# Neighbourhood scores of two heads side by side in the array, and paired outputs of the own block, in an eight-core encoder trunk

## The chip, the cores and the metric

The kernel runs on all 8 cores of one Trainium2 chip, with the same program on each core and other tokens on each. The metric is device microseconds of the slowest core. The cores exchange nothing. TensorE is called PE here, VectorE DVE, ScalarE ACT, and SP is the queue that issues every DMA.

## The reference, cut to what matters

One layer of an encoder over 1024 tokens of width 1024: a modulated RMSNorm, a combined input projection, three token mixers side by side, gates, projections, an output projection, then a SwiGLU block.

```
def neighborhood_attention(q, k, v, rpb):          # 8 heads of 64
    qg = grid(q) * (NA_HEAD_DIM ** -0.5)
    ...
    s = jnp.einsum('bhrqd,bhrjkd->bhrqjk', qg, k_band).astype(jnp.float32) + bias.astype(jnp.float32)
    s = jnp.where(col_mask[:, None, :], s, NEG_INF)
    p = jax.nn.softmax(s.reshape(bsz, NA_HEADS, rows, GRID_W, wr * GRID_W), axis=-1)
    o = jnp.einsum('bhrqjk,bhrjkd->bhrqd', p, v_band)
def chunk_gated_linear_attention(q, k, v, log_a):  # GLA: 4 heads of 64, HGRN2: 4 heads of 128
    ...
    o = o_intra + jnp.moveaxis(o_inter, 0, 2)
def reference(...):
    ...
    merged = (g_na * (o_na @ w_proj_na[l]) + g_gla * (o_gla @ w_proj_gla[l])
              + g_hg * (o_hg @ w_proj_hgrn[l]))
    x = x + gate1 * (merged @ w_out[l])
    h = rmsnorm(x, norm2_w[l]) * (1.0 + scale2) + shift2
    ff = (jax.nn.silu(h @ w_ffn_gate[l]) * (h @ w_ffn_up[l])) @ w_ffn_down[l]
    x = x + gate2 * ff
```

## The kernel before, in words

Each core computes the output of one block of 128 tokens, its own block. The scans of the two linear mixers need states of the other blocks, so keys and values of all 1024 tokens are projected on every core; queries and gates are projected for the own block alone.

**The stream of pieces.** All weights come from memory as a stream of 1 MB pieces of 128x2048, each into one of 14 slots (`RAW`). A piece is split in two: ACT copies it rounded (`high_part`, L942, output `HI`), DVE subtracts that from the raw piece (`low_part`, L544, output `LO`), and PE multiplies three ways (`split_product`, L601: high by high, high by low, low by high; 24 matmuls for a piece of the own block). The pieces have numbers; those that matter here are 18 and 19 (queries of the neighbourhood attention), 20 to 23 (output gates), 24 to 35 (merge gates), 36 to 41 (projections of the three branches), 42 to 45 (output projection), 46 to 67 (FFN gate and up) and 68 to 78 (FFN down). A slot is loaded again once PE is done with the piece that lay in it; piece 37 and 38 go to slots that the attention gives back after its last product (SP waits for `pv_done`), and pieces 43 and 44 to slots of the bias.

**The order.** PE, ACT and DVE each walk the pieces in order, and each engine's instructions run in the order in which they are written. Small work is put behind pieces by tables: the own block's outputs (`outputs`, L760 to L762) behind piece 17, and the attention, step k = 0 to 9, behind pieces 20 to 29 (`NA_AT`, `NA_STEPS`). A step of `attend` on PE first makes the scores of head k (L775, two matmuls with 64 rows into `PG`), then turns the probabilities of head k-1 (five transposes L718 into `PM`), and at k = 3, 5, 7, 9 multiplies them with the values of a pair of heads (L785, into `PV`). DVE adds the bias and takes the maximum (L1509) and its negative (L1512), ACT takes the exponential (L1129), DVE divides by the sum (`normalise`, L1518 and L1519), PE turns, and ACT copies the result out of `PM` (L1111, `NPT`). Between the maximum and the division DVE does the low part of the piece of step k+2.

```
                for h, (tile, rows) in enumerate(HEADS):
                    to = PM[:, head_cols(h)]
                    pe.matmul(to, A[:, PLACE[h], :], VO[:, h // 4, (h % 4) * P:(h % 4 + 1) * P], start=True, stop=False)
                    pe.matmul(to, QD[0][rows, tile, :], SS[rows, tile, 0, :], start=False, stop=False)
                    last = pe.matmul(to, QD[1][rows, tile, :], SS[rows, tile, 1, :], start=False, stop=True)
```

Heads 0 to 3 of the outputs use all 128 rows of the array throughout; heads 4 to 7 use 128 rows for the first matmul and 64 for the other two, the even ones rows 0 to 63 and the odd ones rows 64 to 127.

**The way out.** When the last projection is merged, PE makes the four pieces of the output projection (L624) in two halves of the contraction; the second half waits for `MT`, which ACT copies (L1148) behind the high part of piece 47. DVE adds the residual (L1550 and L1553) behind the low parts of pieces 47 and 48. The FFN follows, where PE is busy until the last piece, and a short end (L1659 to L1669).

## Time and profile before

| | us |
|---|---|
| median of 3 runs | 566.37 (565.65 to 566.89) |
| the profiled execution | 566.37 |
| its span, slowest core (core 2) | 564.6 |
| spans of the 8 cores | 561.2 to 564.6 |
| PE busy in the span | 539.5 (96%) |
| DVE busy | 406.8 (72%) |
| ACT busy | 317.6 (56%) |
| mean granted clock of PE | 0.994 to 0.997 on every core |

Times inside the span count from its start. Besides the span the profiled execution holds 1.8 us (566.37 less 564.6). Busy shares are means over stages with different limits; a busy PE is a PE whose matmuls overlap one another, so how long a matmul holds up the next one is read from the starts of two that follow each other, not from its duration. On the timeline a row may join several instructions of a kind (x20), and the name in brackets behind a row is what ended the engine's idle time before it.

### The profile page before, as it was taken

Reading aid. Unit: us, or ns where it says so; the run is one execution under the profiler, and the core shown is the slowest. Engines: PE = TensorE matmul, PEld = TensorE weight load, DVE = VectorE, ACT = ScalarE, POOL = GpSimd, SP = SyncE. Lnnn points to the kernel's source line nnn. Section 1 sums busy time; section 2 is a strip of 40 time slices with the busy share of each in tenths; the row PEclk is TensorE's granted clock in tenths of the full one; section 3 lists DMA queues with packets and bytes.
Section 4 is the critical chain, followed back from the end, with each engine's and each line's share of the span. In section 5 each row is a group of like instructions: output and inputs, shape, how many; then the busy total and the mean of one; then the engine's idle time right before and its main releaser. Section 6 shows DMA issues by size and latency. Waiting matters only on the chain.

```text
span 564.6 us, 9273 instructions; the slowest of 8 cores (561.2 to 564.6 us)
## 1 busy us (share of the span) xinstructions
PE 539.5 (96%) x3700; PEld 472.9 (84%) x3700; DVE 406.8 (72%) x633; ACT 317.6 (56%) x412; POOL 15.2 (3%) x18
## 2 busy tenths in 40 slices
PE   4898999999999999999999999999999989999994
PEld 1287899888876898899999998877897879999883
DVE  3287756898776665688677864777689468999883
ACT  5543443433325552765645346876995368888851
POOL 0000000000000000001122100000000000000000
PEclk9999999999999999999999999999999989999998
DMA  8988895721340525506322229999999999999950
GB/s 230 337 254 251 243 287 184 227 80 50 111 145 6 164 99 154 215 5 179 131 75 75 75 87 262 332 308 327 302 319 315 338 308 345 336 334 302 340 181 37
DMA packets 21938, 117.88 MB, mean 209 GB/s; under 512 B 2168, under 2 KB 6664, under 8 KB 9096
## 3 DMA queue, kind: packets, MB, share of 16 engines
q1 hardware_dynamic: 21896, 117.30, 65.0%
q8 instruction: 29, 0.48, 0.4%
q14 instruction: 13, 0.11, 0.1%
HBM read 116.76 MB, written 0.53 MB: 208 GB/s over the span
## 4 chain that ended last, share of the span: by engine, by line
PE 76%; DMA 8%; DVE 6%; ACT 6%; issue 2%; SPq 1%; ACTq 0%; DVEq 0%
PE BANK L601 55%; PE PG L704 5%; DMA RAW<-in_stream 5%; DMA XT<-in_xt 3%; PE PG L731 2%; ACT HI L942 2%; PE PG L748 2%; PE PM L718 2%; PE BANK L660 1%; DVE LO L544 1%; DVE XT L1323 1%; PE BANK L678 1%; PE PG L775 1%; PE PG L797 1%; PE BANK L690 1%
## 5 line engine op out<-in xcount | busy, mean ns | idle before, releaser
L544 DVE TENSOR_TENSOR LO<-RAW,HI 128x2048 fp32r<-128x2048 f32 x72 | 162.0, 2258 | 19.6 <-ACT HI L942 18.3
L601 PE MATMUL BANK<-HI,HS 128*128 128x256 f32 x880 | 162.1, 286 | 1.6 <-DVE LO L544 1.2
L942 ACT ACTIVATE HI<-RAW 128x2048 fp32r<-128x2048 f32 x72 | 136.0, 1893 | 26.6 <-DMA RAW<-in_stream 16.6
L601 PEld LDWEIGHTS BANK<-HI,HS 128*128 128x128 f32 x880 | 137.0, 192 | 4.7 <-issue 2.4
L601 PE MATMUL BANK<-LO,HS 128*128 128x256 f32 x440 | 124.5, 283 | 0.0
L601 PE MATMUL BANK<-HS,HI 128*128 128x512 f32 (+1 forms) x384 | 110.8, 366 | 0.0
L601 PEld LDWEIGHTS BANK<-LO,HS 128*128 128x128 f32 x440 | 84.4, 192 | 0.0
L601 PEld LDWEIGHTS BANK<-HS,HI 128*128 128x128 f32 x384 | 69.7, 188 | 10.2 <-issue 0.2
L601 PE MATMUL BANK<-HS,LO 128*128 128x512 f32 (+1 forms) x192 | 69.7, 363 | 0.0
L1292 DVE CUSTOM_DVE_ANT_0 RAW<-RAW,CB 128x1024 f32<-128x1024 f32 x36 | 44.1, 1225 | 30.1 <-DMA RAW<-in_stream 29.1
L601 PE MATMUL BANK<-HI,H2H 128*128 128x256 f32 x168 | 48.7, 290 | 0.0
L601 PE MATMUL BANK<-LO,H2H 128*128 128x256 f32 x168 | 47.0, 279 | 0.0
L601 PE MATMUL BANK<-HI,H2L 128*128 128x256 f32 x168 | 46.9, 279 | 0.0
L601 PEld LDWEIGHTS BANK<-HS,LO 128*128 128x128 f32 x192 | 36.1, 188 | 4.7
L601 PEld LDWEIGHTS BANK<-HI,H2L 128*128 128x128 f32 x168 | 31.9, 190 | 0.0
L601 PEld LDWEIGHTS BANK<-HI,H2H 128*128 128x128 f32 x168 | 31.7, 189 | 0.0
L601 PEld LDWEIGHTS BANK<-LO,H2H 128*128 128x128 f32 x168 | 31.6, 188 | 0.0
L564 POOL TENSOR_TENSOR XB<-PXO 128x384 f32<-128x384 f32 x14 | 15.0, 1091 | 299.7 <-DVE QD L1463 263.9
L1033 ACT ACTIVATE FB<-BANK 128x512 f32<-128x512 f32 x8 | 4.8, 598 | 30.5 <-PE BANK L601 15.3
L1365 DVE TENSOR_TENSOR_SCAN PX<-FB,CK 128x128 f32<-128x128 f32 x42 | 17.9, 425 | 5.2 <-ACT FB L1103 3.8
L1014 ACT ACTIVATE V<-BANK 128x256 f32<-128x256 f32 x16 | 6.2, 385 | 23.9 <-PE BANK L601 19.2
L704 PE MATMUL PG<-HI,UH 128*128 128x512 f32 x44 | 17.7, 401 | 0.0
(273 smaller groups left out, 790.3 us busy)
## 6 DMA issues: line engine op xcount, KB each, us to landing
RAW<-in_stream SPq DMA_DIRECT2D x100, 1024.0 KB, 10.9
XT<-in_xt SPq DMA_DIRECT2D x4, 1024.0 KB, 13.6
BIAS<-in_bias SPq DMA_DIRECT2D x8, 320.0 KB, 10.1
RAW<-in_stream SPq DMA_DIRECT2D x2, 512.0 KB, 5.7
G<-gate_rows SPq DMA_DIRECT2D x2, 512.0 KB, 11.9
CSTG<-in_cst SPq DMA_DIRECT2D x1, 640.0 KB, 5.5
CB<-in_c SPq DMA_DIRECT2D x1, 512.0 KB, 4.5
XO<-in_xo SPq DMA_DIRECT2D x1, 512.0 KB, 12.6
```

What stands on the lines that cost most here:

```text
L544: ins = engine.tensor_tensor(part(LO, k, *c), part(RAW, k, *c), high_cols(p, *c).bitcast(F32), ALU.subtract)
L564: tell(engine.tensor_tensor(level_half(l, d, half), v[:, :, :, c], r[:, :, :, c], ALU.subtract), diff_ready[d])
L601: last = pe.matmul(to, l, r, start=(k == 0 and m == 0), stop=(k == n - 1 and m == 2))
L660: last = pe.matmul(to[NLR * g:NLR * g + NLR, :], part(RAW, s, (k0 + g) * w, (k0 + g) * w + w), hs(k0 + g, c)[m].bitcast(F32), start=(n == ...
L704: last = pe.matmul(PG[:, h * HALF:(h + 1) * HALF], l[:, t, :], wt(k, h * HALF, HALF)[r], start=(t == 0 and m == 0), stop=(t == KF - 1 and ...
L718: last = pe.transpose(PM[:, n * P:(n + 1) * P], src, IDENT)
L731: last = pe.matmul(PG[rows, d * P:(d + 1) * P], KDT[:, n, rows], (VA if d == 0 else V)[:, n, cols], start=(m == 0), stop=(m == len(ns) - 1))
L748: return pe.matmul(PG[:, head_cols(h)], XB[2 * l % 4][rows, tile, :], XB[2 * l % 4 + 1][rows, tile, :], start=True, stop=True)
L942: F(high_cols(p, 0, width), part(RAW, k, 0, width), ACT.Copy).then_inc(hi_done, 1)
L1014: ins = F(V[:, OTHER.index(pos), cols], to[:, 0:256], ACT.Copy)
L1292: step(dve.tensor_tensor_reduce(w, w, CB[:, :], 1.0, 0.0, ALU.mult, ALU.add, MOD[:, to:to + 1]))
L1365: step(dve.tensor_tensor_scan(PX[:, n, 1:], FB[:, pos * P:(pos + 1) * P], ONES, 1.0, ALU.mult, ALU.mult))
```

## The change

Three things are done.

- **Scores of two heads at once.** At even k the scores of heads k and k+1 are made together, the even head in rows 0 to 63 of the array and into `PG`, the odd one in rows 64 to 127 and into `PM`, their matmuls alternating. `PM` also takes the transposes, so the scores wait until ACT has copied the probabilities of head k-1 out of it, and the next transposes wait until DVE has read the odd head's scores. The products with the values move to k = 4, 6, 8, 9, behind the transposes and ahead of the scores, with a fourth `NPT` buffer. On DVE the two additions of the bias come one behind the other, then the divisions, with a low part behind each; on ACT the two exponentials come together, behind a high part.
- **The own block's outputs in pairs.** Heads 4 and 5, and 6 and 7, are made together: first both matmuls with 128 rows, then the 64-row matmuls of both, direction by direction.
- **The transposes of two columns of modulation** (L895 and L896, copied out by ACT L1211) move from behind the first scores to ahead of the transposes of the queries.

The loads, their sizes, their slots and their order are the same.

```diff
 PG_USES = (["rs"] + [f"st{c}" for c in range(6)] + ["base"] + [f"lv{l}" for l in range(NL)]
-           + [f"s{h}" for h in range(8)] + ["dn"])
-PM_USES = ([f"kd{c}" for c in range(6)] + ["qt", "oa", "nq", "gt"] + [f"pt{h}" for h in range(8)] + ["ot0", "mt0", "mt1"]
+           + [f"s{h}" for h in range(0, 8, 2)] + ["dn"])
+PM_USES = ([f"kd{c}" for c in range(6)] + ["qt", "oa", "nq"] + [f"pt{h}" for h in range(8)] + ["ot0", "mt0", "mt1"]
...
+PV_AT = [4, 6, 8, 9]
...
-                for h, (tile, rows) in enumerate(HEADS):
-                    to = PM[:, head_cols(h)]
-                    pe.matmul(to, A[:, PLACE[h], :], VO[:, h // 4, (h % 4) * P:(h % 4 + 1) * P], start=True, stop=False)
-                    pe.matmul(to, QD[0][rows, tile, :], SS[rows, tile, 0, :], start=False, stop=False)
-                    last = pe.matmul(to, QD[1][rows, tile, :], SS[rows, tile, 1, :], start=False, stop=True)
+                for group in ((0,), (1,), (2,), (3,), (4, 5), (6, 7)):
+                    heads = [(PM[:, head_cols(h)], h) + HEADS[h] for h in group]
+                    for to, h, tile, rows in heads:
+                        pe.matmul(to, A[:, PLACE[h], :], VO[:, h // 4, (h % 4) * P:(h % 4 + 1) * P], start=True, stop=False)
+                    for d in range(2):
+                        for to, h, tile, rows in heads:
+                            last = pe.matmul(to, QD[d][rows, tile, :], SS[rows, tile, d, :], start=False, stop=(d == 1))
                 last.then_inc(pm_done, 1)
 
             def attend(k):
 
-                if k < 8:
+                if 1 <= k <= 8:
+                    pe.wait_ge(p_scaled, k)
+                    if k % 2:
+                        pe.wait_ge(pg_free, PG_AT[f"s{k - 1}"] + 1)
+                    turn(f"pt{k - 1}", [NS[(k - 1) % 2][:, n * P:(n + 1) * P] for n in range(5)])
+                if k in PV_AT:
+                    pair = PV_AT.index(k)
+                    pe.wait_ge(pt_ready, 2 * pair + 2)
...
+                if k < 8 and k % 2 == 0:
                     take_pg(f"s{k}")
...
-                    rows = ROWS[k % 2]
+                    pe.wait_ge(pm_free, PM_AT[f"pt{k - 1}" if k else "nq"] + 1)
                     for lo, hi in ((0, HALF), (HALF, NAT)):
-                        last = pe.matmul(PG[:, lo:hi], NQ[rows, k // 2, :], NK[rows, k // 2, lo:hi], start=True, stop=True)
-                    last.then_inc(pg_done, 1)
...
+                        for m in range(2):
+                            last = pe.matmul(SCORES[m][:, lo:hi], NQ[ROWS[m], k // 2, :], NK[ROWS[m], k // 2, lo:hi],
+                                             start=True, stop=True)
+                            if hi == NAT:
+                                last.then_inc(pg_done if m else even_done, 1)
...
                 if NA_AT <= p < NA_AT + NA_STEPS:
                     assert p != NA_AT or high == P_G[2]
-                    attend(p - NA_AT)
-                    high += p == NA_AT
...
+                    turned_scores(p - NA_AT)
+                    if high < NP and SPLIT_AT[high] <= p or p == NA_AT:
+                        high_part(high)
+                        high += 1
+                    exponentials(p - NA_AT)
...
-                if NA_AT <= p < NA_AT + NA_STEPS:
-                    attend(p - NA_AT)
+                if NA_AT <= p < NA_AT + 8:
+                    k = p - NA_AT
+                    if k % 2:
+                        normalise(k)
+                    else:
+                        attend(k)
+                        attend(k + 1)
+                        normalise(k)
```

**DVE, from the scores of heads 2 and 3 to the low part of piece 25.** `NS_119` and `NS_120` are the score buffers of even and odd heads, `LO_71` is the low part of piece 24 and `LO_66` that of piece 25. Before:

```order
L1509 ISA NS_119,SM<-PG,BIAS_175 128x640 [waits pm_done,x_bias_ld1,pg_done]
L1509 ISA SM 128x1
L1512 TENSOR_SCALAR SM<-SM 128x1 [waits dve_step]
L544 TENSOR_TENSOR LO_71<-RAW_57,HI_81 128x2048 [waits hi_done,max_ready]
L1518 RECIPROCAL SM<-SM 128x1 [waits p_exp]
L1519 TENSOR_SCALAR NS_119<-NS_119,SM 128x640 [waits dve_step]
L1509 ISA NS_120,SM<-PG,BIAS_176 128x640 [waits pm_done,pg_done]
L1509 ISA SM 128x1
L1512 TENSOR_SCALAR SM<-SM 128x1 [waits dve_step]
L544 TENSOR_TENSOR LO_66<-RAW_52,HI_78 128x2048 [waits hi_done,max_ready]
L1518 RECIPROCAL SM<-SM 128x1 [waits p_exp]
L1519 TENSOR_SCALAR NS_120<-NS_120,SM 128x640 [waits dve_step]
```

Now:

```order
L1520 ISA NS_119,SM<-PG,BIAS_176 128x640 [waits pm_done,x_bias_ld1,even_done]
L1520 ISA SM 128x1
L1524 TENSOR_SCALAR SM<-SM 128x1 [waits dve_step]
L1520 ISA NS_120,SM<-PM,BIAS_177 128x640 [waits pm_done,pg_done,max_ready]
L1520 ISA SM 128x1
L1524 TENSOR_SCALAR SM<-SM 128x1 [waits dve_step]
L1530 RECIPROCAL SM<-SM 128x1 [waits p_exp,max_ready]
L1531 TENSOR_SCALAR NS_119<-NS_119,SM 128x640 [waits dve_step]
L547 TENSOR_TENSOR LO_71<-RAW_57,HI_81 128x2048 [waits hi_done]
L1530 RECIPROCAL SM<-SM 128x1 [waits p_exp]
L1531 TENSOR_SCALAR NS_120<-NS_120,SM 128x640 [waits dve_step]
L547 TENSOR_TENSOR LO_66<-RAW_52,HI_78 128x2048 [waits hi_done]
```

The low part of piece 24 stood behind the first maximum of the two and waited for nothing of the attention; it now stands behind both maxima, the exponential of head 2 and its division.

**ACT, from piece 24's high part to the next exponential.** `HI_81<-RAW_57` is the high part of piece 24, `HI_78<-RAW_52` of piece 25, `PAIR_172` before and `PAIR_173` now hold the gates of piece 22, `NPT_122` the probabilities of head 1. Before:

```order
L1111 ACTIVATE NPT_121<-PM 128x640 [waits pm_done,p_exp]
L942 ACTIVATE HI_81<-RAW_57 128x2048 [waits pt_ready,unit_done,raw_ld7]
L1076 ACTIVATE PAIR_172<-BANK 128x256 [waits unit_done]
L1129 ACTIVATE NS_119,SM<-NS_119,SM 128x640 [waits g_ready,max_ready]
L1111 ACTIVATE NPT_122<-PM 128x640 [waits pm_done,p_exp]
```

Now:

```order
L1119 ACTIVATE NPT_121<-PM 128x640 [waits g_ready,pm_done]
L950 ACTIVATE HI_81<-RAW_57 128x2048 [waits pt_ready,unit_done,raw_ld7]
L1084 ACTIVATE PAIR_173<-BANK 128x256 [waits unit_done]
L1119 ACTIVATE NPT_122<-PM 128x640 [waits g_ready,pm_done]
L950 ACTIVATE HI_78<-RAW_52 128x2048 [waits pt_ready,unit_done,raw_ld2]
L1143 ACTIVATE NS_119,SM<-NS_119,SM 128x640 [waits max_ready]
L1143 ACTIVATE NS_120,SM<-NS_120,SM 128x640 [waits max_ready,p_exp]
```

The exponential between the two copies out of `PM` has gone behind them; the copy of head 1's probabilities, for which the scores of heads 2 and 3 now wait, stays behind the high part of piece 24 and so behind that piece's load.

## Rows read from the trace of the kernel before

**Rows 1.** Windows, core 2: PE, PEld, DVE, ACT, POOL busy, PEclk, DMA share, GB/s.
```profile
354.00:360.00 6.00, 6.00 (x42) 4.88 (x41) 4.67 (x8) 5.77 (x6) 0.00 (x0) 1.00 1.01 308
402.00:408.00 6.00, 5.96 (x50) 5.75 (x48) 2.84 (x3) 5.73 (x9) 0.00 (x0) 1.00 0.94 292
408.00:414.00 6.00, 5.11 (x43) 5.11 (x44) 5.42 (x3) 5.64 (x6) 0.00 (x0) 1.00 0.98 311
414.00:420.00 6.00, 5.79 (x48) 5.58 (x48) 4.70 (x3) 5.58 (x6) 0.00 (x0) 1.00 0.91 310
```

**Rows 2.** Timeline of PE in the attention: start us, us, instruction, idle time before.
```profile
374.17 1.34 PE L775 MATMUL PG<-NK,NQ 64*128 64x512 f32 x4
375.44 0.77 PE L718 MATMUL PM<-CK,NS 128*128 128x128 f32 x5
375.96 0.48 PE L601 MATMUL BANK<-HI,HS 128*128 128x256 f32 x2
...
380.28 0.77 PE L718 MATMUL PM<-CK,NS 128*128 128x128 f32 x5
380.98 1.31 PE L785 MATMUL PV<-NPT,NV 128*64 128x128 f32 x20
...
401.95 0.50 PE L601 MATMUL BANK<-HI,HS 128*128 128x256 f32 x2
408.89 0.51 PE L601 MATMUL BANK<-HI,HS 128*128 128x256 f32 x2 [0.94 <-DVE LO L544]
```

**Rows 3.** Windows of L748 alone (PE, PEld): full-row heads, then 64-row heads.
```profile
326.60:327.05 0.45, 0.45 (x6) 0.39 (x4) 1.00 0.00 0
327.10:327.56 0.46, 0.46 (x9) 0.45 (x8) 1.00 0.00 0
```

**Rows 4.** Timeline of PE in the own block's outputs.
```profile
339.17 0.39 PE L760 MATMUL PM<-VO,A 128*128 128x128 f32 x2
339.49 0.48 PE L761 MATMUL PM<-SS,QD 64*128 64x128 f32 x2
...
343.30 0.51 PE L601 MATMUL BANK<-HI,HS 128*128 128x256 f32 x2
```

**Rows 5.** Timeline of ACT in the attention and at the output projection.
```profile
364.15 1.91 ACT L942 ACTIVATE HI<-RAW 128x2048 fp32r<-128x2048 f32 x1 [1.95 <-DMA RAW<-in_stream]
...
366.45 0.83 ACT L1129 ACTIVATE NS<-NS,SM 128x640 f32<-128x640 f32 x1
...
367.40 0.70 ACT L1111 ACTIVATE NPT<-PM 128x640 f32<-128x640 f32 x1
...
448.16 1.91 ACT L942 ACTIVATE HI<-RAW 128x2048 fp32r<-128x2048 f32 x1 [1.20 <-DMA RAW<-in_stream]
```

**Rows 6.** Timeline of DVE in an attention step, at the head gates and the residual.
```profile
375.55 0.82 DVE L1509 CUSTOM_DVE_ANT_0 NS<-PG,BIAS 128x640 f32<-128x640 f32 x1 [2.30 <-PE PG L775]
...
376.72 2.29 DVE L544 TENSOR_TENSOR LO<-RAW,HI 128x2048 fp32r<-128x2048 f32 x1
378.93 0.16 DVE L1518 RECIPROCAL SM<-SM 128x1 f32<-128x1 f32 x1
379.12 0.55 DVE L1519 TENSOR_SCALAR NS<-NS,SM 128x640 f32<-128x640 f32 x1
...
387.84 1.42 DVE L1498 TENSOR_TENSOR O<-O,PAIR 128x512 f32<-128x512 f32 x2
...
455.40 0.42 DVE L1550 TENSOR_TENSOR X<-PV,G 128x256 f32<-128x256 f32 x1
```

**Rows 7.** Timeline of PE behind the output projection.
```profile
454.03 1.89 PE L815 MATMUL PG<-CK 128*128 128x256 f32 x8
457.98 3.44 PE L918 MATMUL PM<-RDIAG,X 128*128 128x128 f32 x16 [2.06 <-DVE RDIAG L1638]
```

**Rows 8.** Windows of core 2 behind that idle time and near the end.
```profile
459.00:460.00 1.00, 1.00 (x7) 1.00 (x6) 0.00 (x0) 0.19 (x1) 0.00 (x0) 0.50 1.02 303
544.00:550.00 6.00, 6.00 (x27) 4.83 (x26) 4.99 (x3) 2.87 (x2) 0.00 (x0) 1.00 0.01 3
```

More of the change, by code:

```diff
@@ L191 @@
 NQ_AT = NA_AT
-GT_AT = NA_AT
 NA_STEPS = 10
+PV_AT = [4, 6, 8, 9]
 OT0_AT = NA_AT + NA_STEPS + 2
@@ L368, in build @@
         NV = at("NV", wk + 32768, [P, 5, HALF])
-        NS = [at(f"NS{k}", wk + k * 3072, [P, NAT]) for k in range(2)]
-        NPT = [at(f"NPT{k}", wk + (6144, 9216, 16384)[k], [P, NAT]) for k in range(3)]
-        O = at("O", wk + 12288, [P, 8, P])
+        NS = [at(f"NS{k}", wk + k * 2560, [P, NAT]) for k in range(2)]
+        NPT = [at(f"NPT{k}", wk + (5120, 7680, 14336, 16896)[k], [P, NAT]) for k in range(4)]
+        O = at("O", wk + 10240, [P, 8, P])
         OTH = at("OTH", wk, [P, 12, P], F32R)
@@ L425, in build @@
         GATES, GG = PAIRS[0:6], PAIRS[6:8]
-        BIAS = [at(f"BIAS{h}", chunk(8 + h) if h < 7 else ss_at, [P, NAT]) for h in range(8)]
+        by_block = lambda ap: ap.rearrange("p (a b) -> p a b", b=P)
+        BIAS = [by_block(at(f"BIAS{h}", chunk(8 + h) if h < 7 else ss_at, [P, NAT])[:, :]) for h in range(8)]
         NW = at("NW", q_at + 4096, [P, 2, P])
@@ L757, in outputs @@
                 pe.wait_ge(v_ready, 32)
-                for h, (tile, rows) in enumerate(HEADS):
-                    to = PM[:, head_cols(h)]
-                    pe.matmul(to, A[:, PLACE[h], :], VO[:, h // 4, (h % 4) * P:(h % 4 + 1) * P], start=True, stop=False)
-                    pe.matmul(to, QD[0][rows, tile, :], SS[rows, tile, 0, :], start=False, stop=False)
-                    last = pe.matmul(to, QD[1][rows, tile, :], SS[rows, tile, 1, :], start=False, stop=True)
+                for group in ((0,), (1,), (2,), (3,), (4, 5), (6, 7)):
[5 more added lines that the diff above has]
+                            last = pe.matmul(to, QD[d][rows, tile, :], SS[rows, tile, d, :], start=False, stop=(d == 1))
                 last.then_inc(pm_done, 1)
             def attend(k):
-                if k < 8:
+                if 1 <= k <= 8:
[6 more added lines that the diff above has]
+                    pe.wait_ge(pt_ready, 2 * pair + 2)
+                    for n in range(5):
+                        for h in (2 * pair, 2 * pair + 1):
+                            last = pe.matmul(PV[ROWS[h % 2], pair * P:(pair + 1) * P], NV[:, n, h * 64:(h + 1) * 64],
+                                             NPT[h % 4][:, n * P:(n + 1) * P], start=(n == 0), stop=(n == 4))
+                    last.then_inc(pv_done, 1)
+                if k < 8 and k % 2 == 0:
                     take_pg(f"s{k}")
@@ L772, in attend @@
                         pe.wait_ge(nv_ready, 10)
-                    rows = ROWS[k % 2]
+                    pe.wait_ge(pm_free, PM_AT[f"pt{k - 1}" if k else "nq"] + 1)
                     for lo, hi in ((0, HALF), (HALF, NAT)):
-                        last = pe.matmul(PG[:, lo:hi], NQ[rows, k // 2, :], NK[rows, k // 2, lo:hi], start=True, stop=True)
-                    last.then_inc(pg_done, 1)
-                if 1 <= k <= 8:
-                    pe.wait_ge(p_scaled, k)
-                    turn(f"pt{k - 1}", [NS[(k - 1) % 2][:, n * P:(n + 1) * P] for n in range(5)])
-                if k >= 3 and k % 2:
-                    pair = (k - 3) // 2
-                    pe.wait_ge(pt_ready, 2 * pair + 2)
-                    for n in range(5):
-                        for h in (2 * pair, 2 * pair + 1):
-                            last = pe.matmul(PV[ROWS[h % 2], pair * P:(pair + 1) * P], NV[:, n, h * 64:(h + 1) * 64],
-                                             NPT[h % 3][:, n * P:(n + 1) * P], start=(n == 0), stop=(n == 4))
-                    last.then_inc(pv_done, 1)
+                        for m in range(2):
[3 more added lines that the diff above has]
+                                last.then_inc(pg_done if m else even_done, 1)
             def modulation_sums(n):
@@ L1122, in level_exp, with turned_scores, exponentials @@
                     own(act, F(level_half(l, d, 1), level_half(l, d, 1), ACT.Exp), exp_ready)
-            def attend(k):
-                if k == 0:
-                    high_part(P_G[2])
-                if k < 8:
-                    act.wait_ge(max_ready, k + 1)
-                    own(act, F(NS[k % 2][:, :], NS[k % 2][:, :], ACT.Exp, bias=SM[:, 18 + k % 2:19 + k % 2],
-                               accum_out=SM[:, 24 + k:25 + k]), p_exp)
+            def turned_scores(k):
                 if 1 <= k <= 8:
-                    if k >= 4:
-                        act.wait_ge(pv_done, (k - 4) // 2 + 1)
-                    turned(f"pt{k - 1}", NPT[(k - 1) % 3][:, :], pt_ready)
+                    if k >= 5:
+                        act.wait_ge(pv_done, (k - 5) // 2 + 1)
+                    turned(f"pt{k - 1}", NPT[(k - 1) % 4][:, :], pt_ready)
                     act.sem_inc(pm_free, 1)
+            def exponentials(k):
+                if k < 8 and k % 2 == 0:
+                    for h in (k, k + 1):
+                        act.wait_ge(max_ready, h + 1)
+                        own(act, F(NS[h % 2][:, :], NS[h % 2][:, :], ACT.Exp, bias=SM[:, 18 + h % 2:19 + h % 2],
+                                   accum_out=SM[:, 24 + h:25 + h]), p_exp)
             def root(dst, src, width):
```

35 lines of the change are left out of this document (17 added, 18 removed).

## The prediction

> **What bounds the kernel now.** I read the windows first, then the timelines of the three engines in the attention, then the chain backwards from the end. The windows say that the middle of the kernel is tight on two sides at once: during the attention PE is busy for all of a 6 us window at full clock while the DMA share is 1.01 [rows 1]. In the three windows behind it the share is 0.94, 0.98 and 0.91, so some 1.0 us of DMA time in 18 is free there (0.06, 0.02 and 0.09 of 6 us each): loads wait for slots that PE has not given back yet. The timelines say how tight the engines are on each other. PE hardly stops in the attention: scores of a head hold it 1.27 us (374.17 to 375.44), five transposes 0.52 us ahead of a piece and 0.70 us ahead of the products with the values, those products 1.24 us by their spacing (1.31 us as the row counts them), a piece 2.97 us and 0.08 us more where 64-row work follows (375.96 to 380.28 is a piece and a score) [rows 2]. Before its scores DVE waited 2.30 us for PE, while the low part, 2.21 us from its start to the next instruction, lay beside the exponential [rows 6]. So PE sets the pace, and DVE and ACT have slack, but only in this order of instructions. Two places wait for a load: the high part of piece 24 at 364.15 after 1.95 us, and that of piece 48 at 448.16 [rows 5]. From about 461 us PE works without a stop, and the loads are through long before: share 0.01 from 544 us on [rows 8]. What is early or late at the output projection is therefore early or late at the end.
>
> **What the change removes on PE.** Do two 64-row matmuls side by side in the array overlap? This kernel has them already: in the level scores four full-row weight loads fall into 0.45 us, and in the next 0.46 us, with the heads of 64 rows, eight [rows 3]. So a pair costs one. Four scores of 1.27 us go [rows 2]: 5.1 us. In the outputs heads 4 to 7 take 339.17 to 343.30, 4.13 us [rows 4]. A full-row matmul of 128 columns is two passes of 0.11 us (four weight loads in 0.45 us [rows 3]), and a change of rows adds about 0.1 us (339.17 to 339.49 for two passes [rows 4]). Paired, a group is four passes of 128 rows, four of 64 and two changes, 0.88 + 0.2 = 1.08 us, and two groups 2.15 us: 2.0 us go. Moving the two transposes of modulation costs the first scores one small copy on ACT, some 0.4 us, and gives it back behind them; it counts nothing, since the stretch is covered by the load below. In sum PE has 7.1 us less to do.
>
> **What the change adds.** It adds no work; it adds waits, and they are on engines that run in order.
>
> First wait, once: the scores of heads 2 and 3 need `PM` empty, so they wait for ACT's copy of head 1. That copy is written behind the high part of piece 24, whose load lands at 364.15 [rows 5]. The load is in a queue that is full (share 1.01 [rows 1]), so no earlier slot moves it. From there ACT needs 2.30 us for the high part and the gates' copy (364.15 to 366.45) and 0.8 us for the copy, with its signal: the paired scores start at 367.3. Whatever was saved before, the 2.0 us of the outputs too, waits here; before, the scores of head 2 were made long ahead and those of head 3 at about this time.
>
> Second wait, in each pair: the low part of piece k+2 stands behind both maxima and the division of head k. From the start of the scores: 1.38 us to the first addition (374.17 to 375.55 [rows 2, 6]); two additions with their maxima 2 x 1.17 us (375.55 to 376.72); the exponential, 0.95 us (366.45 to 367.40 [rows 5]), lies beside the second; reciprocal and scaling 0.74 us; the low part 2.21 us [rows 6]. That is 6.7 us until PE can start piece k+2. Meanwhile PE has the scores 1.27, piece k+1 2.97 and transposes 0.52, together 4.8 us: **1.9 us idle in each pair**. Then piece k+2 2.97, transposes 0.70 and products 1.24 lead to the next scores, 4.9 us. A period is 11.6 us. So the pairs start at 367.3, 378.9 and 390.5.
>
> The last pair has the head gates as well, two instructions in 1.42 us [rows 6], now between the division of head 6 and the low part of piece 28: piece 28 starts at 390.5 + 6.7 + 1.45 = 398.65. Behind it come that piece, transposes, products, piece 29 and the last products, 2.97 + 0.70 + 1.24 + 3.05 + 1.24 = 9.2 us, so piece 30 starts at 407.85. Before, it started at 401.95 [rows 2]: **5.9 us later**.
>
> **What of it comes back.** The 0.94 us that PE waited for a low part at 408.89 [rows 2] are covered then, and two smaller waits of this kind, 0.45 us together by the 0.21 us that the window from 414 us lacks [rows 1] and a like one at the last projection. That leaves 4.5 us. Behind the output projection DVE's last residual started at 455.40, 1.4 us after PE was done at 454.03 [rows 6, 7]; it was held by the low part of piece 48, whose load had just landed [rows 5]. If that load stayed on time, 1.4 us more would be absorbed and 3.1 us remain. I do not take that: loads of the pieces from 37 on are issued when the last products are done or when PE gives a slot back, the share of 0.91 to 0.98 [rows 1] shows them waiting for that already, so they move with PE by about as much. I take 4.5 us, with 3.1 us as the near end. The paired outputs, the four `NPT` buffers and the moved products change nothing further: their work is the same and ACT and DVE are waiting there.
>
> **The sum.** The profiled execution took 566.37 us, and so did the median of the runs: 566.4 + 4.5 = **570.9 us**.
>
> The rule against this change is known: the Trainium skill (TensorEngine Tiling (Array Packing), PSUM Bottleneck) says that tiling speeds up TensorE but not the evacuation of PSUM. Here the trace agrees in that the copies, additions and exponentials stay as long as they are while the order puts more of them between two pieces.
>
> **Rivals.**
> - *Faster, since PE's work is what counts.* In favour: PE is the pace-setter of the attention and 7.1 us of it go. It would need low parts early enough, and in the written order they are not. If the waits were hidden all the same, the loads would bind: only the 1.0 us of free DMA time could be won before piece 48's load, giving 565.4 us. Only if loads shifted too could it be 566.4 - 7.1 = 559.3 us. The same page (Theoretical Speedup) states up to 2x for a contraction of 64, which for the scores is the 5.1 us above. Chances 0.10 and 0.03.
> - *No change.* If piece 24's load did not hold the scores of heads 2 and 3, they could start when head 1's copy is done, some 2.4 us earlier (the load wait was 1.95 us, and the high part would then be done ahead). It decides if the saved 2.0 us of the outputs let that load start as much earlier. Then 5.9 - 2.4 = 3.5 us, less 1.4 us of waits covered and 1.4 us of slack at the residual: +0.7 us, 567.1 us. Against it: the queue is full in that stretch. Chance 0.12.
> - *Worse, through PE's clock.* Before, PE idled 2.06 us ahead of 457.98 and its granted clock was 0.50, the 1.2 GHz level, a microsecond later [rows 7, 8]. The new order has idle stretches of 1.9 us four times and one of about 3 us ahead of the scores of heads 2 and 3. Where the lower level falls on scores, transposes and products, it doubles what PE does on the chain: 1.27 us for a score, up to 3 us for two such falls, 574 us. The Trainium skill (TensorE: Matmul & The Clock Gate) calls the throttled state the default that activity releases. Chance 0.13.
>
> **How the numbers follow.** My forecast has 0.62, between 3.1 us and some 6 us later (569.5 to 572.5). About 0.2% of the time, 1.1 us, is what a measurement of this kernel can tell from no change. Faster by more than that has the first rival's 0.13 (565.4 lies at its edge, and I count it there); within it 0.12; slower 0.75. The range leaves out the faster cases and what lies above 574: **566.5 to 574.0**.
>
> **What the new profile would show.** Scores of both heads in 1.3 us together; a pause of PE ahead of the second pair of scores that ends on ACT's copy, behind a high part that waited for its load; pauses of 1.9 us ahead of pieces 24 and 26 and 3.3 us ahead of piece 28, all ended by a low part; piece 30 near 408 us; and the residual 3 to 5 us later. I am wrong if those pauses are missing, if piece 30 starts before 404 us, or if the attention is late and the residual is not.

## The result and the profile after

The changed kernel took 572.44 us (median of 8 runs, the kernel before 565.74 us in its 8 beside them): a ratio of 1.0111, 95% interval 1.0096 to 1.0126. By this ratio, which is used from here on, the change costs 6.3 us (the medians as they stand are 6.7 us apart); the forecast was 4.5 us, 570.9 us in all. The profiled execution took 572.47 us, its slowest core (core 2) a span of 570.7 us, 6.1 us more than before. Ratios here and below leave out executions in which one die ran at a lower clock than the other throughout. Line numbers of the changed kernel are up to some twenty higher: L601 is L604, L942 is L950, L544 is L547, the scores are L794, the transposes L721, the additions L1520.

PE in the outputs of heads 4 to 7, which answers to [rows 4] (start us, duration, instruction):

```profile
339.37 0.61 PE L764 MATMUL PM<-VO,A 128*128 128x128 f32 x4
...
340.55 0.71 PE L764 MATMUL PM<-VO,A 128*128 128x128 f32 x4
...
341.84 0.51 PE L604 MATMUL BANK<-HI,HS 128*128 128x256 f32 x2
```

The four heads take 2.47 us in place of 4.13. PE in the attention on the same core, beside [rows 2]; in brackets the idle time before an instruction and what ended it:

```profile
352.62 0.66 PE L794 MATMUL PG<-NK,NQ 64*128 64x512 f32 x1 [1.23 <-ACTq L1214]
352.63 0.69 PE L794 MATMUL PM<-NK,NQ 64*128 64x512 f32 x1
...
360.40 0.50 PE L604 MATMUL BANK<-HI,HS 128*128 128x256 f32 x2 [1.44 <-DVE LO L547]
...
367.74 1.19 PE L794 MATMUL PG<-NK,NQ 64*128 64x512 f32 x1 [3.67 <-ACTq L1137]
...
386.96 0.50 PE L604 MATMUL BANK<-HI,HS 128*128 128x256 f32 x2 [1.44 <-DVE LO L547]
...
399.88 0.51 PE L604 MATMUL BANK<-HI,HS 128*128 128x256 f32 x2 [2.88 <-DVE LO L547]
...
410.53 0.51 PE L604 MATMUL BANK<-HI,HS 128*128 128x256 f32 x2
```

The two heads of a pair start 0.01 us apart and run together. PE waits for the second pair of scores (367.74), for piece 26 (386.96) and for piece 28 (399.88), and piece 30 starts at 410.53 against 401.95 before. ACT and DVE say why, beside [rows 5, 6]:

```profile
364.55 1.91 ACT L950 ACTIVATE HI<-RAW 128x2048 fp32r<-128x2048 f32 x1 [3.26 <-DMA RAW<-in_stream]
...
366.85 0.70 ACT L1119 ACTIVATE NPT<-PM 128x640 f32<-128x640 f32 x1
...
455.81 1.91 ACT L950 ACTIVATE HI<-RAW 128x2048 fp32r<-128x2048 f32 x1 [0.38 <-DMA RAW<-in_stream]
```

```profile
381.73 0.82 DVE L1520 CUSTOM_DVE_ANT_0 NS<-PG,BIAS 128x640 f32<-128x640 f32 x1 [3.43 <-PE PG L794]
...
384.62 2.29 DVE L547 TENSOR_TENSOR LO<-RAW,HI 128x2048 fp32r<-128x2048 f32 x1
...
396.10 1.41 DVE L1507 TENSOR_TENSOR O<-O,PAIR 128x512 f32<-128x512 f32 x2
397.54 2.29 DVE L547 TENSOR_TENSOR LO<-RAW,HI 128x2048 fp32r<-128x2048 f32 x1
...
463.05 0.42 DVE L1562 TENSOR_TENSOR X<-PV,G 128x256 f32<-128x256 f32 x1
```

Head 1's copy (366.85) stands behind a high part whose load had only just landed. DVE waits 3.43 us for the scores and only then makes both additions and, behind them, the low part that PE wants. Two things the forecast did not have are in the windows of core 2, beside [rows 1, 8] (PE, PEld, DVE, ACT, POOL busy, PEclk, DMA share, GB/s):

```profile
402.00:408.00 6.00, 6.00 (x54) 5.66 (x53) 5.10 (x3) 3.01 (x3) 0.00 (x0) 0.84 0.37 124
408.00:414.00 6.00, 6.00 (x61) 5.70 (x60) 1.43 (x3) 4.37 (x7) 0.00 (x0) 1.00 0.28 102
...
544.00:550.00 6.00, 6.00 (x28) 4.82 (x27) 4.96 (x3) 3.44 (x2) 0.00 (x0) 1.00 0.98 341
```

The DMA engines were full to 0.94 and 0.98 in the first two of these before; now some 8.1 us of their time (0.63 and 0.72 of 6 us) is unused, because the next loads wait for PE: in 395 to 430 us SP waited 5.8 us for the last products and up to 7.9 us for a piece. In the 6 us ahead of these windows the share is 0.74 where it was 1.00, so about as much DMA time goes unused as PE is late. The high part of piece 48 follows, 7.65 us later (455.81 against 448.16), and the loads are still running at 544 us. The clock (PE busy, PEclk, DMA share, GB/s), first on core 2, then on core 0 at the same times:

```profile
366.50:372.50 6.00, 4.76 (x19) 0.50 0.99 328
401.00:404.00 3.00, 3.00 (x17) 0.52 0.11 46
```

```profile
366.50:372.50 6.00, 5.08 (x37) 1.00 1.01 341
401.00:404.00 3.00, 3.00 (x35) 1.00 0.73 188
```

And cores of this execution (span, mean granted clock; those left out, 5 and 7, have 568.7 and 568.6 us):

```profile
core 0: 566.1 us, clock 0.997
core 1: 566.1 us, clock 0.995
core 2: 570.7 us, clock 0.988
core 3: 568.9 us, clock 0.992
core 4: 570.6 us, clock 0.991
...
core 6: 566.7 us, clock 0.995
```

On cores 0 and 1 the clock never fell in the attention, on each of the other six at least once; core 0 had 563.3 us before. On core 2 it was at the lower level (1.2 GHz) for both stretches behind the long pauses.

### The profile page after: what moved, and what is told of

Read it like the earlier page. It is cut to its first block, busy times and chain, and to the rows that moved or that the text cites. A ratio compares the mean times of both kernels' runs of the same rounds, so it can differ in the third digit from the quotient of the medians.

```text
span 570.7 us, 9269 instructions; the slowest of 8 cores (566.1 to 570.7 us)
## 1 busy us (share of the span) xinstructions
PE 536.2 (94%) x3700; PEld 471.1 (83%) x3700; DVE 406.6 (71%) x633; ACT 318.3 (56%) x412; POOL 15.2 (3%) x18
## 4 chain that ended last, share of the span: by engine, by line
PE 76%; DMA 8%; DVE 7%; ACT 5%; issue 1%; SPq 1%; DVEq 0%; ACTq 0%
PE BANK L604 55%; PE PG L707 5%; DMA RAW<-in_stream 5%; DMA XT<-in_xt 3%; PE PG L734 2%; PE PG L751 2%; ACT HI L950 2%; PE PM L721 2%; DVE LO L547 2%; PE BANK L663 1%; DVE XT L1332 1%; PE BANK L681 1%; DVE NS L1520 1%; PE PG L794 1%; SPq L511 1%
## 5 line engine op out<-in xcount | busy, mean ns | idle before, releaser
L547 DVE TENSOR_TENSOR LO<-RAW,HI 128x2048 fp32r<-128x2048 f32 x72 | 161.9, 2257 | 20.0 <-ACT HI L950 19.1
L604 PE MATMUL BANK<-HI,HS 128*128 128x256 f32 x880 | 164.8, 290 | 6.8 <-DVE LO L547 6.3
L950 ACT ACTIVATE HI<-RAW 128x2048 fp32r<-128x2048 f32 x72 | 136.1, 1893 | 30.3 <-DMA RAW<-in_stream 24.1
L604 PEld LDWEIGHTS BANK<-HI,HS 128*128 128x128 f32 x880 | 139.3, 195 | 10.9 <-DVE LO L547 7.5
L604 PE MATMUL BANK<-LO,HS 128*128 128x256 f32 x440 | 125.7, 286 | 0.0
L604 PE MATMUL BANK<-HS,HI 128*128 128x512 f32 (+1 forms) x384 | 110.8, 366 | 0.0
L604 PEld LDWEIGHTS BANK<-LO,HS 128*128 128x128 f32 x440 | 85.7, 195 | 0.0
L604 PEld LDWEIGHTS BANK<-HS,HI 128*128 128x128 f32 x384 | 69.7, 188 | 10.2 <-issue 0.2
L604 PE MATMUL BANK<-HS,LO 128*128 128x512 f32 (+1 forms) x192 | 69.7, 363 | 0.0
L604 PE MATMUL BANK<-HI,H2H 128*128 128x256 f32 x168 | 48.7, 290 | 0.0
L604 PE MATMUL BANK<-LO,H2H 128*128 128x256 f32 x168 | 47.0, 280 | 0.0
L604 PE MATMUL BANK<-HI,H2L 128*128 128x256 f32 x168 | 46.9, 279 | 0.0
L604 PEld LDWEIGHTS BANK<-HS,LO 128*128 128x128 f32 x192 | 36.1, 188 | 4.7
L604 PEld LDWEIGHTS BANK<-HI,H2L 128*128 128x128 f32 x168 | 31.9, 190 | 0.0
L604 PEld LDWEIGHTS BANK<-HI,H2H 128*128 128x128 f32 x168 | 31.7, 189 | 0.0
L604 PEld LDWEIGHTS BANK<-LO,H2H 128*128 128x128 f32 x168 | 31.6, 188 | 0.0
## 6 DMA issues: line engine op xcount, KB each, us to landing
G<-gate_rows SPq DMA_DIRECT2D x2, 512.0 KB, 11.6
```

The lines of the kernel that those rows point to most:

```text
L547: ins = engine.tensor_tensor(part(LO, k, *c), part(RAW, k, *c), high_cols(p, *c).bitcast(F32), ALU.subtract)
L604: last = pe.matmul(to, l, r, start=(k == 0 and m == 0), stop=(k == n - 1 and m == 2))
L950: F(high_cols(p, 0, width), part(RAW, k, 0, width), ACT.Copy).then_inc(hi_done, 1)
```

## The experiments

All ratios are to the kernel before, timed beside the kernel on the same chip. The change was at 1.0111. Line numbers in the diffs are left out.

### The low part ahead of the additions

```diff
...
+                        if k >= 2:
+                            low_part(dve, low)
+                            low += 1
                         attend(k)
                         attend(k + 1)
                         normalise(k)
```

> The changed kernel with one thing reordered on DVE: the low part of the next piece is taken ahead of the two additions of a pair (pairs 2, 4 and 6) instead of behind them. My theory (DVE's low part, behind two additions, an exponential and a division, sets when PE gets its next piece): PE no longer waits for a low part of pieces 24, 26 and 28, so the 1.4 us pauses of the change disappear. The low part, 2.2 us, lies in the time in which DVE waited for the scores, so a pair of scores starts every 10.0 us instead of 11.6, piece 30 starts at 402 to 404 us instead of 410.6, and the whole takes 566 to 568 us, 4.5 to 6.5 less than the change. Rival A (the late load of piece 24 alone makes the change late, since it holds the second pair of scores): the second pair of scores stays at 367.7 us and everything behind it stays too, 572 us. Rival B (the pause is only moved: the scores' additions are now behind a low part whose load lands late, so DVE gives the bank back later): period 11.6 us as before, 571 to 573 us.

Measured: 0.9984 (0.9967 to 1.0001), 564.22 us. PE of core 0 and DVE of core 3:

```profile
358.38 0.50 PE L604 MATMUL BANK<-HI,HS 128*128 128x256 f32 x2 [1.44 <-DVE LO L547]
363.80 0.66 PE L794 MATMUL PG<-NK,NQ 64*128 64x512 f32 x1 [1.74 <-ACTq L1137]
...
373.53 0.69 PE L794 MATMUL PG<-NK,NQ 64*128 64x512 f32 x1
...
383.29 0.69 PE L794 MATMUL PG<-NK,NQ 64*128 64x512 f32 x1
```

```profile
374.00 2.29 DVE L547 TENSOR_TENSOR LO<-RAW,HI 128x2048 fp32r<-128x2048 f32 x1 [0.47 <-ACT HI L950]
377.08 0.82 DVE L1520 CUSTOM_DVE_ANT_0 NS<-PG,BIAS 128x640 f32<-128x640 f32 x1 [0.80 <-PE PG L794]
```

From the second pair to piece 30 no instruction of PE waits any more, the period is 9.73 and 9.76 us (it was 11.48), and DVE's wait for the scores is 0.80 us in place of 3.43. Both rivals fall: the period is 1.7 us shorter, and against the change the ratio is 1.3% lower, 7.2 us. The two were not timed side by side (the last run says what that leaves uncertain), and some 0.5 us of the 7.2 lies where this edit changes nothing: on the mean of the cores the second pair comes 13.9 us behind the first where it was 14.5. The gain is more than I expected, for three further reasons in the trace: the low part of piece 28 now also stands ahead of the head gates (all of its 2.88 us pause goes), the clock no longer falls there, and the DMA share of core 0 at 402 to 408 us is 1.00 again (0.58 there in the change). The Trainium skill (PSUM — Partial Sum Buffer, Engine vs sequencer instructions) states that the queues of ScalarE and VectorE are strictly first in, first out; this case's trace agrees: the low part, 2.2 us of work that waited for nothing in the attention, ran only when DVE had waited 3.43 us for the scores.

### Head 1's copy ahead of the high part of piece 24, and both together

```diff
                     turned_scores(p - NA_AT)
-                    if high < NP and SPLIT_AT[high] <= p or p == NA_AT:
+                    if p != NA_AT + 1 and (high < NP and SPLIT_AT[high] <= p or p == NA_AT):
                         high_part(high)
...
-                while high < NP and SPLIT_AT[high] <= p:
+                while high < NP and SPLIT_AT[high] <= p and p != NA_AT + 1:
```

> The changed kernel with one thing reordered on ACT: the copy of head 1's turned scores is issued ahead of the high part of piece 24, which waits for its load, instead of behind it. My theory (the second pair of scores waits for that copy and so for the load): the pair starts near 364 us or as soon as piece 22 is done, 2.5 to 3.5 us earlier than 367.7; PE's pause ahead of it falls from 3.7 us to under 1 us and TensorE's granted clock does not fall there. But the low part of piece 24 is still behind the additions, the high part is still as late as its load (364.5 us plus 1.9), and the periods stay 11.6 us: piece 30 some 3 to 4 us earlier (407), the whole 568 to 570 us. Rival A (the load of piece 24 itself sets the pace, not the order behind it): the scores start earlier, but piece 24 and all behind it stay where they are; 572 us. Rival B (PE's clock, not the wait, is the cost at this place): the gain is the 1.2 us of the slow scores alone; 571.2 us.

Measured: 1.0077 (1.0057 to 1.0097), 0.34% or 1.9 us under the change. PE and ACT of core 2:

```profile
364.41 0.66 PE L794 MATMUL PG<-NK,NQ 64*128 64x512 f32 x1 [0.93 <-ACTq L1137]
...
395.37 0.80 PE L604 MATMUL BANK<-HI,HS 128*128 128x256 f32 x2 [2.88 <-DVE LO L547]
```

```profile
363.51 0.70 ACT L1119 ACTIVATE NPT<-PM 128x640 f32<-128x640 f32 x1 [0.16 <-PE PM L721]
```

The wait is 0.93 us, no longer on a load, and the scores start 11.9 us behind the first pair instead of 15.1. Since 1.9 us is less than that gain, part of it went back: the pause ahead of piece 28 is still 2.88 us, and the clock fell behind it on cores 0 to 5. Rival A is wrong: piece 24 moved with the scores, to 370.99 us on core 2 where it was 375.49. Rival B, 1.2 us, is not excluded by the time alone, but by the start of the scores.

The two edits in one kernel, the low part ahead only from pair 4 on:

> The changed kernel with both reorderings: the copy of head 1 ahead of the high part of piece 24 on ACT, and the low parts ahead of the additions on DVE for the pairs 4 and 6 (for the pair 2 it stays behind, since its high part is the late one). My theory (two waits in order, each removed by its own edit, and their costs add): second pair of scores near 364, periods of 10.0 us where the low part was moved, piece 30 at 401 to 403 us, and the loads move forward with PE as far as the queue lets them, so the whole is 565 to 567 us, within 0.3% of the kernel before, perhaps 1 us better. Rival A (once the waits are gone PE's 7.1 us of saved work show in full): 559 to 561 us. Rival B (the two edits act on the same wait and do not add): the same time as the better of the two alone, 566.5 to 568 us.

Measured: 0.9957 (0.9941 to 0.9972), 561.75 us. PE of core 0, the third and fourth pair of scores and piece 30:

```profile
375.00 0.69 PE L794 MATMUL PG<-NK,NQ 64*128 64x512 f32 x1
...
384.77 0.69 PE L794 MATMUL PG<-NK,NQ 64*128 64x512 f32 x1
...
398.83 0.50 PE L604 MATMUL BANK<-HI,HS 128*128 128x256 f32 x2
```

This run and the one above it differ only in the low parts of pairs 4 and 6 and were timed side by side on one chip: 1.0077 against 0.9957, 6.8 us for nothing but the place of a low part in DVE's order. That is the firmest number for the second wait. The sum of the two edits would be 1.0111 - 0.0127 - 0.0034 = 0.9950; they add within what these runs can tell (the low part of pair 2 stays behind here), and rival B falls. So does rival A: 2.4 us under the kernel before, not 7. The DMA share on core 0 was 0.99 and 1.00 in the windows from 402 us, so the loads are the likely bound of what is left; no run changed them alone.

### The head gates one step later

```diff
-                if p == NA_AT + 6:
-                    head_gates(g_ready, 4, og_ready)
...
                         low_part(dve, low)
                     low += 1
+                if p == NA_AT + 7:
+                    head_gates(g_ready, 4, og_ready)
```

> The changed kernel with the four rows of head gates on DVE moved from ahead of the low part of piece 28 to one step later, behind it. My theory (1.4 us of gates lie on the way to piece 28, and the longer pause there lets TensorE's clock fall on several cores): piece 28 starts 1.4 us earlier on every core, and on the cores where the clock fell there (2, 3, 4, 5) up to 1.7 us more comes back; the whole is 569.3 to 571 us, 1.4 to 3 less than the change. Rival (the loads behind piece 37, not PE, set the later part, so the attention's end does not matter): 572.4 us, the same as the change.

Measured: 1.0052 (1.0028 to 1.0075), from three executions around 567.1 us, 0.59% or 3.3 us under the change. The pause ahead of piece 28 on core 0:

```profile
393.72 0.50 PE L604 MATMUL BANK<-HI,HS 128*128 128x256 f32 x2 [1.43 <-DVE LO L547]
```

1.43 us where it was 2.88: the gates are worth their 1.41 us there, and on cores 0, 1, 6 and 7 the clock did not fall behind it. Of the gain over 1.4 us, some 0.6 us lies at the load of piece 24, where the edit changes nothing (the second pair 13.9 us behind the first on the mean of the cores, 14.5 in the change); the rest is of the size of the clock's price, but not shown to be it. The rival does not fit: piece 28 and the whole both came earlier.

### One part of the change at a time

The changed kernel with the outputs head by head again (`for group in ((0,), (1,), (2,), (3,), (4,), (5,), (6,), (7,))`):

> The changed kernel with the own block's outputs head by head again, as before the change, and the scores still in pairs. My theory (what the outputs save is waited for again, since the load of piece 24 and the copy behind it hold the second pair of scores): first pair of scores 1.5 to 2 us later, second pair unchanged within 0.3 us; the whole the same as the change, 1.009 to 1.013 of before. The shorter pause of PE may let the clock fall on fewer cores, which would make it up to 0.5 us faster. Rival (PE's work counts in full there): 1.6 to 2 us slower than the change, 1.014 to 1.015.

Measured: 1.0125 (1.0110 to 1.0140), 571.23 us. On core 0 the first pair starts at 353.5 us and the second at 366.0 (352.1 and 366.4 in the change). The first is later, the second is not. The intervals overlap, so nothing was measured that the outputs are worth there; but the rival's 1.6 to 2 us are at their edge, and the change was timed on another chip. The next run decides it. The clock fell on all eight cores, not on fewer as I had thought possible.

The kernel before with the paired outputs alone:

> The kernel before with one part of the change alone: the outputs of heads 4 to 7 in pairs, the scores one head at a time as before. My theory (behind the outputs the attention is held by the load of piece 24 and by the full DMA queue): the outputs end 1.6 us earlier (two pairs of 1.28 us in place of 4.13), head 0's scores start that much earlier, and from head 3's scores on nothing moves by more than 0.3 us; the whole is the same as before, 0.998 to 1.001. Rival A (PE's work counts in full): 1.6 us faster, 0.997. Rival B (more idle time on PE lets its clock fall): slower, 1.002 or more.

Measured: 1.0005 (0.9993 to 1.0018). The outputs take 2.47 us there too, and the time does not move: what was saved ahead of a stretch with a DMA share of 1.0 did not reach the end. Both rivals fall. The whole of the change's loss is in the paired scores and what moved with them.

### The clock: matmuls in the pauses

```diff
+                    if k == 1:
+                        pe.wait_ge(pg_free, PG_AT["s0"] + 1)
+                        idle_products(3, CK[:, 0:256])
...
+                    if k == 2:
+                        idle_products(14, CK[:, 0:256])
...
+                    idle_products({1: 5, 3: 5, 5: 5, 7: 12}.get(p - NA_AT, 0), CK[:, 0:256])
```

> The changed kernel with matmuls whose result nobody reads (0.22 us each) put into six pauses of PE: 3 ahead of the transposes of head 0, 5 ahead of piece 22, 14 ahead of the second pair of scores, 5 ahead of pieces 24 and 26, 12 ahead of piece 28. Each pause on an undisturbed core is at least as long as its filling, so PE's own order and every other engine's work stay as they are. My theory (the waits in order cost about 3 to 4 us, and TensorE's clock, that falls to its lower level behind a long pause on some cores, costs 2 to 3 us more on the slowest core): the granted clock stays at full speed through the attention on all cores, all cores end within 1 us of each other at the time of the change's core 0, and the whole is 2 to 3.5 us faster than the change: 1.005 to 1.008 of before, against 1.011. Rival (the spread of the cores comes from their loads and not from the clock): the same as the change, 1.011.

Measured: 1.0198 (1.0184 to 1.0211), neither of the two. The error was mine and in the size:

```profile
363.56 6.21 PE L830 MATMUL PG<-CK 128*128 128x256 f32 x28
369.70 0.69 PE L799 MATMUL PG<-NK,NQ 64*128 64x512 f32 x1
```

14 idle matmuls are 28 passes and last 6.2 us, not 3.1, and hold the scores up. The mean granted clock was 0.995 to 0.997 on all cores and their spans within 2.8 us, which is what the filling was to do. With half of it (1, 3, 6, 3, 3 and 6):

> The filled version of the changed kernel once more, with the filling that was meant: an idle matmul of this kind takes 0.44 us (two passes of 0.22 us), so the 3, 5, 14, 5, 5 and 12 of the run before were twice as long as the pauses and held PE up by 3.4 us ahead of the second pair of scores and by about 2.8 us ahead of piece 28. Now 1, 3, 6, 3, 3 and 6 matmuls stand in the pauses of 0.63, 1.44, 3.17, 1.43, 1.43 and 2.88 us (those of core 0 of the change). My theory (the clock's fall is a price on top of the waits): granted clock full on all cores through the attention, spans of 565 to 567 us on every core where the change had 566.1 to 570.7, and a ratio to before of 1.004 to 1.008 against the change's 1.011. Rival (the spread comes from the loads): 1.010 to 1.012.

Measured: 1.0080 (1.0057 to 1.0102). Cores, with the slowest and the fastest among them:

```profile
core 2: 566.8 us, clock 0.996
core 3: 565.5 us, clock 0.996
core 4: 566.5 us, clock 0.997
...
core 6: 568.4 us, clock 0.994
core 7: 567.7 us, clock 0.995
```

No core is above 568.4 us where three were at 568.9 or more, and the one whose mean clock is 0.994 fell at the norm, as core 2 did before. That is 1.8 us off the 6.3 by the point estimates; the intervals overlap by 0.0006, so the clock's share is between nothing and some 3.9 us, and the two kernels ran on different chips. The other 4.5 us stay although no core's clock fell in the attention: on this chip they are the waits.

The same on the reordered kernels, first both reorderings with filling of twice the length, then with the right one, then the low parts ahead for all pairs:

> The two reorderings of the run before (head 1's copy ahead of the high part of piece 24; low parts ahead of the additions of pairs 4 and 6) and, in the pauses that are left, such idle matmuls: 3 ahead of head 0's transposes, 4 ahead of piece 22, 4 ahead of the second pair of scores, 6 ahead of piece 24. My theory: with the two reorderings alone, four of eight cores (1, 3, 4, 7) still had their clock fall once, behind the pauses at 356 to 360 us, and ended 1 to 2.5 us later than the best; filled, all cores end like core 0 or 5 (558 us of span), and the whole is 560 to 561.5 us where the same without filling took 561.75, a ratio of 0.992 to 0.995. Rival (the fall does not come from the pause, or the filling itself holds PE up): ratio 0.9957 or above.

> Both reorderings (head 1's copy ahead of the high part of piece 24; low parts ahead for pairs 4 and 6) with the filling that was meant: 1, 3, 2 and 3 idle matmuls of 0.44 us ahead of head 0's transposes, piece 22, the second pair of scores and piece 24. My theory: all cores at full clock and at 558 to 559.5 us of span, ratio 0.992 to 0.995 (0.9957 unfilled, 0.9988 with filling twice as long as the pauses). Against the run with low parts ahead for all pairs it loses the 1.5 us pause ahead of piece 24, so it should be the slower of the two by 0.5 to 1.5 us. Rival: no gain over 0.9957.

> The changed kernel with the low parts ahead of the additions for all pairs (as in the first run) and idle matmuls of 0.44 us in the three pauses that were left there: 1 ahead of head 0's transposes, 3 ahead of piece 22, 3 ahead of the second pair of scores. My theory: without filling, six of eight cores fell to the lower clock once behind these pauses and ended at 557.6 to 562.5 us of span, the two that did not at 556.4 and 558.3; filled, all end at 556.5 to 558.5 us and the whole takes 0.990 to 0.993 of before, where it took 0.9984 unfilled. Rival (the pauses differ by core because the load of piece 24 lands at different times, and that alone spreads the cores): 0.996 to 0.999.

Measured: 0.9988 (0.9976 to 1.0000), 1.0002 (0.9975 to 1.0029, from two executions) and 0.9986 (0.9963 to 1.0009), where the unfilled ones had 0.9957 and 0.9984. None of my theories for these three held: there was no gain, although in the last the clock stayed up in the attention on every core but core 6. In the first the filling itself held PE up: from the second pair to the third it was 12.35 us, 11.44 unfilled, so at least that much of its missing gain is the filling. On core 0 of the last, ACT and PE at the output projection:

```profile
442.06 1.91 ACT L956 ACTIVATE HI<-RAW 128x2048 fp32r<-128x2048 f32 x1 [8.66 <-DMA RAW<-in_stream]
```

```profile
444.51 5.45 PE L627 MATMUL BANK<-RAW,MT 128*128 128x256 f32 x24 [1.06 <-ACT MT L1163]
...
455.40 2.02 PE L932 MATMUL PM<-RDIAG,X 128*128 128x128 f32 x16 [1.99 <-DVE RDIAG L1665]
```

PE waits there for copies that stand behind late loads. The filled kernels had run on other chips than the unfilled, so the last run was the unfilled kernel with both reorderings once more, on yet another:

> The kernel with both reorderings and no filling once more, unchanged, since the filled kernels were timed on another chip than the unfilled ones (there the kernel before took 566.4 us, here it had taken 564.8). If the unfilled kernel gives 0.994 to 0.997 of before again, filling the pauses was what cost the gain (1.0002 and 0.9988 filled); if it gives 0.999 to 1.001, the gain depends on the chip, that is on how fast its loads are, and filling costs nothing.

Measured: 0.9997 (0.9981 to 1.0013). The same kernel has two results on two chips, and the intervals do not meet. What differs is how fast the loads are: in the 50 us from 345 us, with a DMA share of 1.00 in both, they moved 319 GB/s here and 325 in the first timing (mean of the eight cores; the kernel before and the change had 318 and 319, the second and third filled kernel 317 and 318, the first 323). Windows of core 3 from this run, then from the first timing (PE busy, PEclk, DMA share, GB/s):

```profile
538.00:544.00 6.00, 6.00 (x28) 1.00 0.61 225
```

```profile
538.00:544.00 6.00, 6.00 (x28) 1.00 0.02 10
```

On this core the same loads were through some 4 us later (0.61 against 0.02 of 6 us, and 1.01 against 0.88 of the 6 us ahead), on the mean of all cores 2.1 us, and the high part behind piece 47's load stood at 443.96 us against 441.00. It fits that PE's gain and its clock are worth nothing where the loads bind, but each chip was tried once and the loads were never changed alone. It follows, too, that comparisons between the runs above that were not made side by side are uncertain by about 0.4%. The first, second, third and fourth kernel ran side by side: low part 0.9984, copy 1.0077, both 0.9957, gates 1.0052, and their order among each other does not hang on the chip.

## Why the prediction came out as it did

- **Direction and mechanism.** Right: waits in the written order cost more than PE's saved work gives. Putting the low part ahead, with not one matmul changed, takes the loss away (1.0077 to 0.9957 side by side).
- **PE's saved work.** The scores' 1.28 us for two heads are as forecast. The outputs' groups took 1.18 and 1.29 us where 1.08 was taken: 1.66 us saved, not 2.0. It made no difference, as the run with the outputs alone shows.
- **First wait.** Forecast 367.3 us, measured 367.74 on core 2 and 366.43 on core 0; moving the copy confirms the cause.
- **Second wait.** Forecast a period of 11.6 and pauses of 1.9 us, measured 11.48 and 1.44. From the scores to the piece it was 6.62 us (6.7 forecast); the pause is shorter since PE had more to do ahead of it, 6.62 - 1.44 = 5.18 us where 4.8 were taken. Ahead of piece 24 it was 0.33 us on core 2, where the slow clock filled it, and 1.43 us on core 0.
- **The last pair.** Forecast 3.3 us of pause ahead of piece 28, measured 2.88, and the gates' 1.41 us of it are confirmed by moving them.
- **Piece 30.** Forecast at 407.85, 5.9 us late, measured 406.54 on core 0, where the clock stayed up (402.39 before: +4.15 us), and 410.53 on core 2 (+8.6). **This term was mis-sized, in both directions:** the waits are 1.7 us smaller than forecast, and the clock, which the sum put at nothing and which had a chance of 0.13 as a rival by itself, came on top of them. On core 2 the second pair of scores took 2.44 us (367.74 to 370.18) in place of 1.28, and piece 28 4.5 us in place of 3. Against core 0 these two falls cost 1.17 and 1.49 us, 2.7 together, close to the rival's 3 us; the rest is that its second pair was 1.3 us later already.
- **What comes back.** Forecast 1.4 us; on core 0, 4.15 less the 2.8 us by which its span grew are 1.35 us. On core 2 the last residual started at 463.05 us, 7.65 later than before, exactly as much later as piece 48's high part: the 1.4 us that this place could have absorbed were not absorbed, as the forecast chose and its near end of 3.1 us did not. The loads moved with PE; what was not foreseen is that the DMA engines stand unused for 8.1 us on the way. At the norm 1.42 us came back because the clock stayed up: its products took 2.02 us where they had taken 3.44 [rows 7].
- **The sum.** Forecast +4.5 us, measured +6.3. That they are this near is partly luck, since waits taken too large stand against a clock taken at nothing. In the eight executions behind the ratio, 9 of the 64 core spans have a mean clock of 0.995 or more, and these are 564.5 to 566.7 us, 565.9 on average; the other 55 average 568.7. The profile before averages 562.9. So on this chip the waits are worth about 3 us and the clock on the slow cores about as much again. The filled kernel on another chip, 1.0080, puts 4.5 us on the waits and 1.8 on the clock. Both terms are there; how the 6.3 us divide between them stays open between these two.
- **The rivals.** "Faster" was put at 565.4 us by the free DMA time. With the waits mostly removed one chip gave 0.9957, 2.4 us, and another 0.9997: the loads are likely the bound that this rival named, its 1.0 us lies between the two, and the 7.1 us of PE's work showed nowhere. "No change" needed piece 24's load to land earlier; it landed 0.40 us later (364.55 against 364.15).

Against the rule on evacuation the case stands as forecast: the additions took 0.82 us each before and after. The pace was set by where their 2.2 us stood in DVE's queue rather than by their length. Of the clock, the rows show that pauses of 3.67 and 2.88 us on core 2 were followed by the 1.2 GHz level while pauses of 3.17 and 2.88 us on core 0 were not. The Trainium skill (TensorE: Matmul & The Clock Gate, HAM oscillation) tells of a kernel whose every pause is followed by a slow restart; the trace agrees on some cores only. Filling the pauses kept the clock up in the attention of the changed kernel on all cores.

## What to carry to other kernels

When an engine's instruction gets faster by doing two items at once, everything that stood between the two items now stands behind both: list what the in-order engines have queued there, and move what depends on neither item (here 2.2 us of low part) ahead of the wait. Saved work ahead of a stretch in which the DMA engines are full counted for nothing here, and work that was 8.6 us late left DMA engines that had been full unused for about as long. Price the clock as an addition to a new pause and not as an alternative to it, and time a gain under 0.5% on more than one chip.

## What was not expected of the hardware

The clock fell behind pauses that were short: on core 6 of the changed kernel the pauses ahead of head 0's transposes and of piece 22 were 0.87 and 1.44 us, and the granted clock was 0.52 in the 3.5 us from 359.0 us:

```profile
356.00:359.00 3.00, 1.14 (x9) 1.00 1.00 327
359.00:362.50 3.50, 3.06 (x14) 0.52 0.99 356
362.50:366.00 3.50, 1.96 (x17) 1.00 1.01 332
```

PE had been busy for 1.14 of the 3 us before. Cores with the same program and nearly the same pauses did or did not fall. And one kernel gave 0.9957 on one chip and 0.9997 on another, with intervals that do not meet; its loads moved 325 GB/s on the first and 319 on the second.
